# Moving the key decay of the deep tiles from VectorE to GpSimd, and reordering ScalarE's work in the first tile

## The chip, the cores and the metric

The kernel runs on one core of a Trainium2 chip. The metric is the device time of one execution in microseconds (us); the kernel before takes 1520.91 us in the median of three runs (1520.49 to 1521.22). The trace is of one execution that took 1521.33 us, with 1519.5 us between its first and its last instruction.

## The reference

One layer of an encoder with two parallel groups of four heads. A pre-RMSNorm and one input projection (1024 to 4096 columns) feed, per head, a differential attention (two softmaxes over the visible keys, the second subtracted with a factor) and a gated linear recurrence over chunks. A gated merge, an output projection, a residual and a last RMSNorm follow. 2048 prompt frames and 64 sample frames are processed. Cut to what matters here:

```python
scores = einsum('bqhmd,bkhmd->bhmqk', q, k) * SCALE          # attention, two maps m
p = softmax(where(visible, scores + bias, -inf))
a = p[:, :, 0] - lam * p[:, :, 1]
oa = einsum('bhqk,bkhe->bqhe', a, v)

cum = cumsum(log_f)                                          # recurrence
scores = einsum('bhtsd,bhsd->bhts', exp(cum_t - cum_s) * q, k)   # s <= t
o = scores @ v + (q * exp(cum)) @ state
new_state = exp(last) * state + (k * exp(last - cum)).T @ v
```

## The kernel before, in words

The work is cut by head (h = 0 to 3) and, inside a head, by tile t: 16 tiles of 128 prompt frames and a 17th, the sample tile, of 64 frames. For every tile TensorE (PE) projects the frames (`project`, line 533; the matmuls are line 563): half b = 1 of the columns first (the recurrence's), then half b = 0 (queries, keys, values, gate of the attention), eight steps kt each, three matmuls a step. All matrix products are done on float32 split in a high and a low part. The projection of tile t also carries the work of tile t - 1 between its steps: the attention scores (`qk`, matmuls of line 685, one unit for each chunk of 512 keys and each of the two maps), then, in half 0 before step 2, the recurrence's scores (`rec_scores`, lines 588 and 592), and behind the projection `attend` (transposes of the weights, line 626, and the products with the values, line 635). A tile sees 128 (t + 1) keys, so tiles 0 to 3 have one chunk, 4 to 7 two, 8 to 11 three and 12 to 15 four; the sample tile has one.

Each of the five instruction streams is written out by hand, in order, with semaphores between them; nothing is planned at run time, and the SyncE queue (SP) issues all transfers.

- VectorE (DVE) takes the attention scores out of the two PSUM banks `qkb` (`biased_scores`, line 1153; line 1167 adds the bias and keeps the running maximum). PE may fill a bank again only when it has been read. After the second chunk's scores DVE runs `apply_decay` (line 1193): it copies one column (`total`, line 1196) and multiplies the keys by seven sets of decay factors in one instruction of 128x896 (line 1197, `kl`), which releases PE's `rec_scores`. Then come the scores of the third and fourth chunk, the negative maximum (line 1177), the next tile's first steps (lines 1129 and 1130), `sum_scores` (lines 1091 and 1098: five small additions that read and write SBUF) and `combine` (lines 1187 to 1190: the subtraction of the two softmaxes, one instruction for each chunk, which releases PE's transposes of line 626).
- ScalarE (ACT) copies projections out of PSUM (`recurrence_columns`, `attention_columns`), takes the exponentials (line 913 the softmax, line 922 the decay factors) and in the first head makes the high part of the inputs (`x_high`, line 793) and their sums of squares (`x_square`, line 785).
- GpSimd (POOL) makes the exponents (`exponents`, lines 1391 to 1397, thirteen instructions), the head scales, the decayed queries (`apply_decay`, line 1363; lines 1365 and 1370), the gates (lines 1360 and 1361), in the first head the input scales (`x_scale`, lines 1304 to 1306), and in each sample tile eight pieces of the next head's low weights (`split_weights`, line 1324), which come ahead of that tile's exponents.

In the first head's first tile ACT does, in this order: `recurrence_columns`, `x_high(1)`, `x_square(1)`, `x_square(2)`, `copy_recurrence` (line 882), `attention_columns` (line 832), `copy_qk`. PE's first transposes of queries and keys (lines 664 and 665) wait for the first two copies of `attention_columns`, and everything of tile 1 on PE stands behind them. DVE builds the bias table there (lines 1074 to 1077), POOL makes `x_scale(1)` and then tile 0's exponents.

Of the kernel before, what the change touches and what calls it, by code (L numbers as in the profile page):

```python
# [25 lines left out]
P = 128  # L26
# [10 lines left out]
NT = PT + 1  # L37
SAMPLE = NT - 1
# [4 lines left out]
NS = 2 + len(HALVES)  # L43
# [10 lines left out]
def slot_of(t):  # L54

    return t if t < PT else CACHE_SLOT + 1


def keys_of(t):

    if t < PT:
        return 0, P * (t + 1)
    return CACHE_SLOT * P, PAST + DEC


def chunks_of(t):
    k0, n = keys_of(t)
    return [(k0 + c, min(512, n - c), c) for c in range(0, n, 512)]


def blocks_of(t, c):

    k0, w, _ = chunks_of(t)[c]
    return [(b, (k0 + b) // P, min(P, w - b)) for b in range(0, w, P)]


def slot3(t):

    return 2 if t == SAMPLE else t % 2
# [13 lines left out]
def hi_of(b, kt):  # L93

    return (0 if b else KT) + kt + 1


NCH = sum(len(chunks_of(t)) for t in range(NT))
# [9 lines left out]
def build(nc, x_turned, norm_turned, x_prompt, x_sample, cache_k, cache_v, state_h, w_heads, lambda_qk, subln_g, rec_lb,  # L108
# [3 lines left out]
    ALU, ACT, AX = mybir.AluOpType, mybir.ActivationFunctionType, mybir.AxisListType  # L112
    ctx = ExitStack()
    with ctx:
        def sb(name, shape, dt=f32):
            return ctx.enter_context(nc.sbuf_tensor(name, shape, dt))
# [30 lines left out]
        kt_ = sb("kt_", [P, P])  # L147
        dd = sb("dd", [P, NX, P])
        xx = sb("xx", [P, NX, P])
        total = sb("total", [P, 3])  # L150
        kq = sb("kq", [P, 2, NS, P])
        kl = kq[:, 0]
# [21 lines left out]
        def raw_piece(weights, b, kt):  # L174
# [65 lines left out]
        S = {name: ctx.enter_context(nc.semaphore(name)) for name in list(PER) + [  # L240
            "w_lo_vec", "w_lo_pool", "x_in0", "x_in1", "gains_in", "const_in", *(f"raw_in{b}{kt}" for b in range(2) for kt in range(KT)), "xs_out0",
            "xs_out1", "xs_out2", "xr_in0", "xr_in1", "xr_in2", "y_out0", "y_out1", "mixin0", "mixin1",
            "rowsin0", "rowsin1",
            "xt_in0", "xt_in1", "x_sq", "x_rs", "x_hi", "x_lo", "fo_rs_mean",
            "masks_ready", "table_ready", "lam_dots", "lb_shifted", "setup_exp", "vec_setup", "pool_setup",
            "apart", "f0_t", "f0_hi", "f0_lo", "fo_t", "fo_hi", "fo_lo", "fo_mm", "fo_add", "fo_sq", "fo_rs", "fo_y"]}

        def need(eng, h, name, n):

            eng.wait_ge(S[name], h * PER[name] + (PRIME.get(name, 0) + n))  # L250
# [40 lines left out]
        def at_use(h, t, c):  # L291

            if t < SAMPLE:
                return t_use["at", t, c]
            return T_USES - 1 if isinstance(h, int) and h == HEADS - 1 else T_USES
# [480 lines left out]
        def _(act):  # L776
# [5 lines left out]
            def x_square(t):  # L782

                act.wait_ge(S[f"x_in{t % 2}"], 16 * (t // 2) + 16)
                F(x_rows[t % 2], x_rows[t % 2], ACT.Square, accum_out=xsq[:, t:t + 1]).then_inc(S["x_sq"], 1)
# [10 lines left out]
            def split_weights(h, b, pieces):  # L796

                first = isinstance(h, int) and h < 0
                for kt in pieces:
                    if not first:  # L800
                        if kt < KT - 1:
                            need(act, h, "w_freed", (0 if b else KT - 1) + kt + 1)
                        else:
                            need(act, h, ("proj_done", "proj_b")[b], NT)
                    act.wait_ge(S[f"raw_in{b}{kt}"], (h + 1) * 16 + 16)
                    F(w_hi[:, kt, 512 * b:512 * b + 512], raw_piece(h + 1, b, kt), ACT.Copy).then_inc(S["w_hi_ready"], 1)  # L806
# [25 lines left out]
            def attention_columns(h, t, weights):  # L832
                need(act, h, "proj_done", t + 1)
                pa = pab[:, 0, :]
                scale = xrs[:, t:t + 1]
                need(act, h, f"k_out{t % 2}", 16 * (t // 2))
                F(qn[:, :], pa[:, 0:P], ACT.Copy, scale=scale)
                F(kn[:, t % 2, :], pa[:, P:2 * P], ACT.Copy, scale=scale).then_inc(S["qk_nat"], 1)
                weights(0)
                if t == 0:  # L840
                    need(act, h, "v_out", 0)
                F(vv[:, slot_of(t), :], pa[:, 2 * P:3 * P], ACT.Copy, scale=scale)
                weights(1)
                F(zz[:, 0, :], pa[:, 3 * P:4 * P], ACT.Copy, scale=scale)
                F(ez[:, 0, :], pa[:, 3 * P:4 * P], ACT.Exp, scale=nrs[:, t:t + 1]).then_inc(S["a_evac"], 1)
# [22 lines left out]
            def copy_weights(h, t, chunks):  # L868

                for c in chunks:  # L870
                    u = at_use(h, t, c)
                    w = P * len(blocks_of(t, c))
                    need(act, h, "at_t", at_index[t, c] + 1)
                    F(at[:, u % 2, 0:w], tb[:, u % 2, 0:w], ACT.Copy).then_inc(S["t_evac"], 1)  # L874
# [49 lines left out]
            def head(h, first):  # L924
                chain[0] = 0
                for t in range(NT):
                    before = (h, t - 1) if t > 0 else None if first else (h - 1, SAMPLE)
                    if t == SAMPLE:
                        split_weights(h, 1, range(6))
                    recurrence_columns(h, t)  # L930
                    if first and t == 0:
                        x_high(1)
                        x_square(1)
                    if t == SAMPLE:
                        split_weights(h, 1, (6, 7))
                    if before:
                        softmax_exp(*before)
                    if first and t + 2 < NT:
                        x_square(t + 2)
                    if t == SAMPLE and h == HEADS - 1:  # L940
                        first_hi(0)
                    if before:
                        copy_decayed_keys(*before)
                    if t == 0:
                        need(act, h, "head_set", 1)
                    copy_recurrence(h, t)
                    if t == SAMPLE:
                        split_weights(h, 0, (0, 1))
                    chunks = len(chunks_of(before[1])) if before else 0
                    attention_columns(h, t, lambda c: copy_weights(*before, (c,)) if c < chunks else None)  # L950
                    if t == SAMPLE:
                        for c in range(4):
                            if c >= 2:
                                copy_weights(h, t - 1, (c,))
                            split_weights(h, 0, (2 + c,))
                        if h == HEADS - 1:
                            first_hi(1)
                    elif before:
                        copy_weights(*before, range(2, chunks))
                    copy_qk(h, t)  # L960
                    if before:
                        sum_squares(*before)
                    if t == SAMPLE:
                        split_weights(h, 0, (6, 7))
                    decay_exp(h, t)
                    gate_sigmoids(h, t)
                    if first and t + 2 < NT:
                        x_high(t + 2)
# [38 lines left out]
        def _(dve):  # L1007
            v = nc.vector
            tt, stt, ts = v.tensor_tensor, v.scalar_tensor_tensor, v.tensor_scalar
# [183 lines left out]
            def apply_decay(h, t):  # L1193
                at_last = P - 1 if t < PT else DEC - 1
                need(dve, h, "decay_ready", t + 1)
                v.tensor_copy(total[:, slot3(t):slot3(t) + 1], xx[:, NX - 1, at_last:at_last + 1])
                tt(kl[:, :, :], kt_[:, :].unsqueeze(1).to_broadcast([P, NS, P]), xx[:, 0:NS, :], ALU.mult  # L1197
                   ).then_inc(S["k_decayed"], 1)

            def head(h, first):  # L1200
                chain[0] = 0 if first else -2
# [84 lines left out]
        def _(pool):  # L1286
            g = nc.gpsimd
# [75 lines left out]
            def apply_decay(h, t):  # L1363
                need(pool, h, "decay_ready", t + 1)
                g.tensor_tensor(ql[:, 0:2 * P].rearrange("p (l c) -> p l c", l=2),
                                qt[:, :].unsqueeze(1).to_broadcast([P, 2, P]), xx[:, NX - 2:NX, :], ALU.mult)
                for j, s in enumerate(HALVES):
                    late = 2 * P + HP * j
                    halves = [a.rearrange("p (b a r) -> p b a r", a=2, r=s)[:, :, 1, :] for a in (qt[:, :], xx[:, 2 + j, :])]
                    last = g.tensor_tensor(ql[:, late:late + HP].rearrange("p (b r) -> p b r", r=s), *halves, ALU.mult)  # L1370
                last.then_inc(S["q_decayed"], 1)

            def head_scales(h, t, body):

# [80 lines left out]
```

## Time and profile before

| | us |
|---|---|
| median of three runs (lowest, highest) | 1520.91 (1520.49, 1521.22) |
| the profiled execution's own time | 1521.33 |
| its span | 1519.5 |
| PE at work | 1480.6 |
| ACT at work | 988.6 |
| DVE at work | 886.8 |
| POOL at work | 687.2 |
| mean granted TensorE clock | 0.996 |

An engine is at work when one of its instructions runs; a matmul's end is modelled. In a row of the timeline the first number is the start in us from the start of the span, the second the time that the merged instructions took together; behind them stand engine, line, operation, what is written and read, the shape and how many were merged. In square brackets stand the idle time of the engine before the row and what ended it.

### The profile page before, as it was taken

Reading aid. Unit: us, or ns where it says so; the run is one execution under the profiler, and the core shown is the slowest. Engines: PE = TensorE matmul, PEld = TensorE weight load, DVE = VectorE, ACT = ScalarE, POOL = GpSimd, SP = SyncE. Lnnn points to the kernel's source line nnn. Section 1 sums busy time; section 2 is a strip of 40 time slices with the busy share of each in tenths; the row PEclk is TensorE's granted clock in tenths of the full one; section 3 lists DMA queues with packets and bytes.
Section 4 is the critical chain, followed back from the end, with each engine's and each line's share of the span. In section 5 each row is a group of like instructions: output and inputs, shape, how many; then the busy total and the mean of one; then the engine's idle time right before and its main releaser. Section 6 shows DMA issues by size and latency. Waiting matters only on the chain.

```text
span 1519.5 us, 26587 instructions
## 1 busy us (share of the span) xinstructions
PE 1480.6 (97%) x8212; PEld 1253.4 (82%) x8212; DVE 886.8 (58%) x2588; ACT 988.6 (65%) x2721; POOL 687.2 (45%) x1775
## 2 busy tenths in 40 slices
PE   7999999999999999999999999999999999999997
PEld 6788888877888888878888888778888888888886
DVE  6766667675555556575455566754555566732332
ACT  7888888786666666776666666866666767611211
POOL 5665554466454443575544443665544335500000
PEclk9999999999999999999999999999999999999999
DMA  7543333141432222214322222124322221243332
GB/s 288 189 152 127 126 126 123 62 176 50 158 129 70 70 71 66 62 48 162 130 70 70 71 70 66 65 64 144 129 71 70 70 67 41 84 156 134 124 124 69
DMA packets 75713, 157.32 MB, mean 104 GB/s; under 512 B 8576, under 2 KB 45824, under 8 KB 66880
## 3 DMA queue, kind: packets, MB, share of 16 engines
q1 hardware_dynamic: 75584, 155.75, 29.8%
q8 instruction: 63, 1.03, 0.3%
q14 instruction: 66, 0.54, 0.1%
HBM read 111.16 MB, written 44.56 MB: 102 GB/s over the span
## 4 chain that ended last, share of the span: by engine, by line
PE 83%; DVE 8%; ACT 3%; issue 3%; POOL 1%; SPq 1%; DMA 0%; DVEq 0%; POOLq 0%; ACTq 0%
PE pab L563 39%; PE qkb L685 8%; PE oar L635 8%; PE qkb L750 6%; PE pab L750 6%; PE qkb L592 4%; PE tb L626 4%; DVE scores L1167 2%; DVE masked L1098 1%; DVE kq L1197 1%; PE qkb L588 1%; PE oar L608 1%; PE oar L607 1%; PE oar L605 1%; PE tb L737 1%
## 5 line engine op out<-in xcount | busy, mean ns | idle before, releaser
L563 PE MATMUL pab<-w_hi,xr 128*128 128x512 f32 x2176 | 780.9, 402 | 0.5 <-POOL w_lo L1324 0.4
L563 PEld LDWEIGHTS pab<-w_hi,xr 128*128 128x128 f32 x2176 | 410.9, 189 | 80.5 <-ACT w_hi L806 0.9
L563 PE MATMUL pab<-w_lo,xr 128*128 128x512 f32 x1088 | 425.7, 391 | 0.0
L1391 POOL TENSOR_TENSOR dd<-dd 128x64 f32<-128x64 f32 x340 | 106.3, 313 | 505.1 <-DVE dd L1150 505.1
L563 PEld LDWEIGHTS pab<-w_lo,xr 128*128 128x128 f32 x1088 | 206.0, 189 | 33.3
L1118 DVE TENSOR_TENSOR q<-tb,q 64x128 fp32r<-64x128 f32 x136 | 39.3, 289 | 286.7 <-ACT kp L893 285.7
L685 PE MATMUL qkb<-kp,q 128*128 128x512 f32 (+3 forms) x656 | 186.1, 365 | 7.5 <-DVE mxs L1167 5.8
L913 ACT ACTIVATE scores<-scores,nmx 128x128 f32<-128x128 f32 (+16 forms) x136 | 156.6, 1160 | 13.7 <-DVE nmx L1177 13.7
L685 PEld LDWEIGHTS qkb<-kp,q 128*128 128x128 f32 x656 | 118.5, 188 | 48.0 <-issue 15.4
L635 PE MATMUL oar<-vv,at 128*128 128x128 f32 x1104 | 152.4, 277 | 0.0
L853 ACT ACTIVATE fb<-pab,nrs 128x256 f32<-128x256 f32 x68 | 32.3, 475 | 180.1 <-PE pab L563 180.1
L635 PEld LDWEIGHTS oar<-vv,at 128*128 128x128 f32 x1104 | 136.4, 192 | 2.6 <-ACT at L874 0.7
L1167 DVE CUSTOM_DVE_ANT_0 scores<-qkb,bias,mxs 128x512 f32<-128x512 f32 (+2 forms) x192 | 121.5, 646 | 12.2 <-DVE mxs L1167 5.4
L1167 DVE CUSTOM_DVE_ANT_0 scores<-qkb,bias 128x512 f32<-128x512 f32 (+4 forms) x136 | 84.7, 625 | 71.6 <-PE qkb L685 71.5
L1392 POOL TENSOR_TENSOR dd<-dd 128x64 f32<-128x64 f32 x340 | 104.6, 308 | 0.0
L874 ACT ACTIVATE at<-tb 128x512 f32<-128x512 f32 (+3 forms) x164 | 87.8, 535 | 24.3 <-PE tb L626 23.9
L1370 POOL TENSOR_TENSOR kq<-qt,xx 128x64 f32<-128x64 f32 x340 | 102.6, 335 | 0.0
L1190 DVE SCALAR_TENSOR_TENSOR scores<-scores,cneg 128x512 f32<-128x512 f32 (+4 forms) x164 | 100.6, 662 | 2.4
L1098 DVE TENSOR_TENSOR masked<-masked 128x64 f32<-128x64 f32 x340 | 89.0, 262 | 11.8 <-DVE masked L1091 0.2
L903 ACT ACTIVATE q<-tb 64x128 fp32r<-64x128 f32 x272 | 74.0, 272 | 28.3 <-PE tb L665 25.6
L626 PE MATMUL tb<-ident,scores 128*128 128x128 f32 x552 | 81.5, 274 | 6.4 <-DVE scores L1190 5.6
L1197 DVE TENSOR_TENSOR kq<-kt_,xx 128x896 f32<-128x896 f32 x68 | 85.4, 1256 | 0.0
(158 smaller groups left out, 2721.6 us busy)
## 6 DMA issues: line engine op xcount, KB each, us to landing
xr<-xs SPq DMA_DIRECT2D x51, 1024.0 KB, 5.3
xs<-xr SPq DMA_DIRECT2D x17, 1024.0 KB, 3.9
w_raw<-in_w_heads SPq DMA_DIRECT2D x48, 256.0 KB, 6.1
w_raw<-in_x_turned SPq DMA_DIRECT2D x17, 512.0 KB, 4.5
mix<-mx SPq DMA_DIRECT2D x68, 128.0 KB, 2.2
xr<-mix SPq DMA_DIRECT2D x17, 512.0 KB, 5.1
w_raw<-in_x_prompt SPq DMA_DIRECT2D x16, 512.0 KB, 3.9
scores<-in_x_prompt SPq DMA_DIRECT2D x16, 512.0 KB, 4.5
```

The lines of the kernel that those rows point to most:

```text
L563: last = mm(pab[:, b, :], x, w[:, kt, 512 * b:512 * b + 512], start=(kt == 0 and part == 0 and w is w_hi), stop=(kt == KT - 1 and part == 1))
L626: last = tr(tb[0:n, u % 2, b:b + P], scores[:, 0, chunks[c][2] + b:chunks[c][2] + b + n], ident[:, :])
L635: last = mm(oar[:, 0, 0:VD], at[0:n, u % 2, b:b + P], vv[0:n, slot, :], start=(c == 0 and j == 0), stop=(c == len(chunks) - 1 and j == len ...
L685: last = mm(qkb[:, u % 2, 0:w], q2[:, m, part, :], kp[:, m, k0:k0 + w], start=(part == 0), stop=(part == 1))
L750: last = mm(bank[:, b, :], x, w[:, kt, 512 * b:512 * b + 512], start=(kt == 0 and part == 0 and w is w_hi), stop=(kt == KT - 1 and part == 1))
L913: last = F(scores[:, m, 0:n], scores[:, m, 0:n], ACT.Exp, bias=nmx[:, m:m + 1], scale=SCALE, accum_out=sums[:, m:m + 1])
L1098: summed = tt(late, late, level, ALU.add)
L1167: v.tensor_tensor_reduce(out=scores[:, m, off:off + w], in0=qkb[:, u % 2, 0:w], in1=bias[:, zero + off:zero + off + w], scale=1.0, scalar= ...
L1190: stt(scores[:, 0, off:off + w], scores[:, 1, off:off + w], cneg[:, 0:1], scores[:, 0, off:off + w], ALU.mult, ALU.add).then_inc(S["combin ...
L1370: last = g.tensor_tensor(ql[:, late:late + HP].rearrange("p (b r) -> p b r", r=s), *halves, ALU.mult)
L1391: g.tensor_tensor(o[:, :, 0, :], ref, c[:, :, 0, :], sub)
L1392: g.tensor_tensor(o[:, :, 1, :], c[:, :, 1, :], ref, sub)
```

## The change

Two edits. First, for prompt tiles with three or more chunks (t = 8 to 15, in each of the four heads) the multiplication of the keys is taken out of VectorE's `apply_decay` and put into GpSimd's, behind the queries and ahead of the gates; VectorE keeps the copy of `total`. Second, in the first head's first tile ScalarE's `attention_columns` goes ahead of `copy_recurrence`, and the two `x_square` go behind it.

```diff
+def by_pool(t):
+
+    return t < SAMPLE and len(chunks_of(t)) >= 3
...
                     recurrence_columns(h, t)
                     if first and t == 0:
                         x_high(1)
-                        x_square(1)
+                        attention_columns(h, t, lambda c: None)
...
-                    if first and t + 2 < NT:
+                    if first and 0 < t < NT - 2:
                         x_square(t + 2)
...
-                    attention_columns(h, t, lambda c: copy_weights(*before, (c,)) if c < chunks else None)
+                    if first and t == 0:
+                        x_square(1)
+                        x_square(2)
+                    else:
+                        attention_columns(h, t, lambda c: copy_weights(*before, (c,)) if c < chunks else None)
...
                 v.tensor_copy(total[:, slot3(t):slot3(t) + 1], xx[:, NX - 1, at_last:at_last + 1])
-                tt(kl[:, :, :], kt_[:, :].unsqueeze(1).to_broadcast([P, NS, P]), xx[:, 0:NS, :], ALU.mult
-                   ).then_inc(S["k_decayed"], 1)
+                if not by_pool(t):
+                    tt(kl[:, :, :], kt_[:, :].unsqueeze(1).to_broadcast([P, NS, P]), xx[:, 0:NS, :], ALU.mult
+                       ).then_inc(S["k_decayed"], 1)
...
                 last.then_inc(S["q_decayed"], 1)
+                if by_pool(t):
+                    g.tensor_tensor(kl[:, :, :], kt_[:, :].unsqueeze(1).to_broadcast([P, NS, P]), xx[:, 0:NS, :], ALU.mult
+                                    ).then_inc(S["k_decayed"], 1)
```

## Rows read from the trace of the kernel before

**Rows 1.** The page, part 1: busy time, share of the span, instructions

```profile
PE 1480.6 (97%) x8212; PEld 1253.4 (82%) x8212; DVE 886.8 (58%) x2588; ACT 988.6 (65%) x2721; POOL 687.2 (45%) x1775
```

**Rows 2.** Waits of PE: us in total, times, longest us

```profile
PE qkb L685 <- DVE mxs L1167: 5.8, 12, 1.0
PE tb L626 <- DVE scores L1190: 5.6, 4, 1.5
```

**Rows 3.** Single lines: duration in ns (min/median/max), first and last start, form

```profile
L1197 DVE TENSOR_TENSOR kq<-kt_,xx x68: 1070/1082/2152, 37.9 to 1311.4; 128x896 f32<-128x896 f32 x68
...
L1324 POOL TENSOR_TENSOR w_lo<-w_raw,w_hi x32: 1273/1293/2132, 320.8 to 1296.5; 128x512 fp32r<-128x512 f32 x32
...
L1098 DVE TENSOR_TENSOR masked<-masked x340: 224/225/1220, 43.7 to 1319.8; 128x64 f32<-128x64 f32 x170
```

**Rows 4.** Timeline, head 3, tile 12: PE's and DVE's last scores

```profile
1220.56 0.62 PE L685 MATMUL qkb<-kp,q 128*128 128x512 f32 x2
...
1221.54 0.74 DVE L1167 CUSTOM_DVE_ANT_0 scores<-qkb,bias,mxs 128x512 f32<-128x512 f32 x1
...
1222.44 0.41 PE L685 MATMUL qkb<-kp,q 128*128 128x128 f32 x2 [0.26 <-DVE mxs L1167]
```

**Rows 5.** Timeline, head 3, tile 15: from POOL's weight pieces to PE's transposes

```profile
1286.88 10.91 POOL L1324 TENSOR_TENSOR w_lo<-w_raw,w_hi 128x512 fp32r<-128x512 f32 x8
...
1289.93 1.38 PE L685 MATMUL qkb<-kp,q 128*128 128x512 f32 x4 [0.98 <-DVE mxs L1167]
...
1293.51 1.85 DVE L1098 TENSOR_TENSOR masked<-masked 128x64 f32<-128x64 f32 x2
...
1295.66 2.46 DVE L1098 TENSOR_TENSOR masked<-masked 128x64 f32<-128x64 f32 x3
...
1298.49 2.74 DVE L1190 SCALAR_TENSOR_TENSOR scores<-scores,cneg 128x512 f32<-128x512 f32 x4
...
1299.39 1.29 PE L626 MATMUL tb<-ident,scores 128*128 128x128 f32 x8 [1.06 <-DVE scores L1190]
```

**Rows 6.** Timeline, head 0, tile 0: ACT, POOL, DVE and PE

```profile
24.54 2.18 DVE L1022 SCALAR_TENSOR_TENSOR xr<-w_raw,gn,xr 128x128 fp32r<-128x128 f32 x8
...
25.83 1.05 ACT L785 ACTIVATE w_raw<-w_raw 128x1024 f32<-128x1024 f32 x1
...
27.07 0.19 POOL L1304 TENSOR_SCALAR xms<-xsq 128x1 f32<-128x1 f32 x1 [3.16 <-ACT w_raw L785]
...
29.43 0.45 PE L664 MATMUL tb<-ident,qn 128*128 128x128 f32 x1 [4.14 <-ACT kn L838]
...
30.55 2.29 DVE L1076 SCALAR_TENSOR_TENSOR bias<-bias 128x2048 f32<-128x2048 f32 x1
...
30.63 2.36 POOL L1391 TENSOR_TENSOR dd<-dd 128x64 f32<-128x64 f32 x1
...
32.96 0.29 POOL L1392 TENSOR_TENSOR dd<-dd 128x64 f32<-128x64 f32 x1
...
35.92 1.17 ACT L922 ACTIVATE xx<-dd 128x1152 f32<-128x1152 f32 x1 [4.10 <-POOL dd L1397]
...
37.85 2.44 POOL L1370 TENSOR_TENSOR kq<-qt,xx 128x64 f32<-128x64 f32 x5
...
39.05 3.48 DVE L1022 SCALAR_TENSOR_TENSOR xr<-w_raw,gn,xr 128x128 fp32r<-128x128 f32 x8
...
40.39 0.46 PE L588 MATMUL qkb<-kq 128*128 128x128 f32 x2 [0.62 <-issue]
```

**Rows 7.** Windows: busy us of each engine, then PEclk (granted clock), DMA share, GB/s

```profile
28.30:35.00 6.70, 5.57 (x14) 4.45 (x15) 5.26 (x9) 3.39 (x14) 5.68 (x11) 0.50 0.74 251
...
331.70:333.30 1.60, 0.07 (x1) 0.03 (x1) 1.50 (x6) 1.57 (x5) 0.00 (x1) 1.00 0.00 0
...
1510.50:1513.00 2.50, 0.09 (x1) 0.00 (x0) 1.23 (x1) 1.11 (x2) 0.00 (x0) 1.00 0.00 0
1513.10:1515.00 1.90, 0.00 (x0) 0.00 (x0) 0.92 (x1) 0.00 (x0) 0.73 (x2) 0.50 0.00 0
```

## The prediction

> **What bounds the kernel now.** I read the page's busy times first: PE works 1480.6 of 1519.5 us [rows 1], so a gain can only come out of the 38.9 us in which PE stands still. The waits of PE come second. The change aims at the one on VectorE's score reads, 5.8 us in 12 waits, and next to it stands one on VectorE's subtraction, 5.6 us in 4 waits, one for each head [rows 2]. Third, the timelines of three places: tile 12, where the short last chunk waits for a score read [rows 4]; tile 15, where PE first waits 0.98 us for a score read and then 1.06 us for the subtraction [rows 5]; and the first tile, where PE stands 4.14 us and, eleven us later, another 0.62 us [rows 6]. About 0.2% (3.0 us) is what a measurement of this kernel can tell from no change.
>
> **The moved multiplication: its price.** On VectorE it takes 1.082 us [rows 3], and the scores of the third chunk stand behind it. On GpSimd the trace doesn't show a 128x896 product. The nearest row is its 128x512 subtraction, 1.293 us in the median [rows 3]. A wider product isn't cheaper than that, and at the same rate for each element it takes 1.293 x 896 / 512 = 2.26 us. I take 2.2 us; the ends for the range are 1.3 and 2.6. PE isn't held by it: the two gate products stand between the queries' decay and the row at 1286.88 [rows 5], so the keys would be ready before 1287.6, some 2 us ahead of where VectorE delivers them in that tile (its product takes the row's maximum of 2.15 us there). The gates end 2.2 us later; ScalarE's next gate copies come later still, so that costs nothing, and if that cover were gone ScalarE would be late by the difference.
>
> **Tiles 12 to 14.** The reads of the third chunk no longer start a microsecond late. What is late next is PE itself: the second unit of the third chunk ends at 1220.56 + 0.62 = 1221.18. PE followed 0.16 us behind a read (1221.54 + 0.74 = 1222.28, PE at 1222.44); with the same hand-over each way the read would run from 1221.34 to 1222.08 and PE go on at 1222.24 in place of 1222.44 [rows 4]. That is 0.2 us of a stall of 0.4, for the short chunk can't be hidden under the read ahead of it. Three tiles in four heads: 12 x 0.2 = **2.4 us gained**. Bounds: 0, and the 12 waits less tile 15's four, 5.8 - 4 x 0.98 = 1.9, with as much again in the queue's own delays, say 4. Tiles 8 to 11 have no such wait, so nothing.
>
> **Tile 15.** Here VectorE's product is blocked to 2.15 us by GpSimd's weight piece beside it [rows 3], and PE's wait of 0.98 us [rows 5] would go, about 1.0 us. What is late next is the subtraction that releases PE's transposes, and GpSimd decides when it can run. VectorE's small additions take 0.225 us alone but 1.85 us for two and 2.46 us for three while the weight pieces run [rows 3, 5]: each waits for a whole piece to end. The eight pieces end at 1286.88 + 10.91 = 1297.79, and the subtraction starts 0.7 us later, at 1298.49. After the change the pieces start 2.2 us later and lose the one blocking (2.13 - 1.29 = 0.84): they end at about 1299.15, one every 1.26 us. The additions, one microsecond earlier at 1292.4, fall into the third piece; one addition passes at the end of each of pieces three to seven, so the fifth, free in the row, is held too and ends at about 1298.0. The factor and the first subtraction then meet piece eight. The subtraction also reads two SBUF tiles; the nearest row for such an instruction beside GpSimd is the input split of line 1022, 2.18 us for eight alone and 3.48 us with GpSimd's products beside them [rows 6]. So the first 0.69 us subtraction (2.74 / 4) ends between 1299.4 and 1299.9, in the row at 1299.18: 0.2 to 0.75 us later. I take 0.5: the microsecond gained at the score read is waited out at the transposes, and half a microsecond more. Four heads: **2.0 us lost**, with -4.0 (all of the freed wait kept) and +3.0 as ends.
>
> The Trainium skill has a rule that speaks against this change: by "SBUF — State Buffer" (two separate sides) a GpSimd instruction and a VectorE instruction with two SBUF inputs shut each other out for the whole of the one that came first. By it the tiny factor ahead of the subtraction waits as well, the loss is the upper 0.75 us, and this term would be 3.0 us in place of 2.0. The stretched additions [rows 5] agree; no row shows the subtraction itself beside GpSimd.
>
> **The first tile.** The attention's copies would start where the first square does, at 25.83. The two squares (2.1 us) and the recurrence's copies (an estimated 0.7 us, what is left) that stood ahead of them go behind, so PE's transposes start at about 26.6 in place of 29.43 [rows 6]. But PE is released in tile 1 by GpSimd's decayed queries, done at 37.85 + 2.44 = 40.29, and after 0.62 us of waiting starts at 40.39. That product hangs on ScalarE's exponential at 35.92, which waited 4.10 us for GpSimd's exponents. So the end of this stretch is set by the exponents. They stand behind the input scale of tile 1, which waits for the square (27.07); with the square two us later it starts at about 29.1 and runs into VectorE's bias step of 2.29 us, beside which even a 128x64 step took 2.36 us in place of 0.29 [rows 6]. The bias step itself comes some 0.8 us earlier, as the recurrence's copies do, and ends at about 32.0. From there the rest of the scale and thirteen exponent steps (ten of them from 32.96 to 35.9 in the row) end at about 36.3, 0.4 us later than before: **0.4 us lost**, between 0.6 gained (the wait at 40.39) and 0.7 lost. The 4.14 us at the start only move to two later waits of PE. SP's row load behind the second square comes at most two us later; its rows are squared in tile 1, after the wait that ends at 40.39: nothing.
>
> **The clock.** After PE's 4.14 us wait the granted clock was 0.50 from 28.3 to 35.0 us, with 5.57 us of PE work in it; behind the last matmul it was still 1.00 after 2.5 us without one and 0.50 from 1513.1 on; in tile 15's present wait it stayed at 1.00 [rows 7]. The longer wait for the subtraction comes to 1.06 + 1.0 + 0.5 = 2.6 us in head 3 and up to 1.5 + 1.0 + 0.5 = 3.0 us in the others [rows 2, 5]. These lie nearest to the rows in which the clock fell to 1.2 GHz, and a shift of a few tenths decides. A fall costs between 0 and 5.57 / 2 = 2.8 us, since half-speed work takes twice its time; nothing covers the products with the values right behind that wait, so I take 1.7. With two of the four: **3.4 us lost** (0 to 11).
>
> **Sum.** -2.4 + 2.0 + 0.4 + 3.4 = +3.4 us on the profiled execution's own 1521.33 us, 1524.7. That execution lies 0.42 us above the median, so the median should be **1524.3 us**, 0.22% slower than 1520.91.
>
> **Rivals.** *The clock holds* (chance 0.30): everything as above, but tile 15's wait stays short of a fall. For it: the present wait leaves the clock alone. Against it: the new one is twice as long. It gives -2.4 + 2.0 + 0.4 = 0, 1520.9 us, no change. *The subtraction isn't pushed back* (0.22): VectorE gets between the weight pieces, or GpSimd's product is near its 1.3 us, the additions pass one piece earlier, and PE keeps what it gains at the score reads. For it: the subtraction's own kind of instruction is seen beside GpSimd only in the first tiles. Against it: the blocked additions, in the same place of every head. It gives -2.4 - 4.0 + 0.4 = -6.0, 1514.9 us, or -3 us, 1518, where only part is kept: faster, and the point from which it decides is the third weight piece ending after, not before, the first addition. *The first tile keeps its gain* (0.06): the exponents come no later and PE takes over 2.7 of its 4.14 us. Against it: the 0.62 us wait shows that PE was early anyway. It gives 3.4 - 0.4 - 2.7 = +0.3, 1521.2 us. The forecast keeps 0.42. That the change doesn't do what it says is no case: the keys' product has one place in each stream.
>
> **Chances and range.** Slower by over 0.2%: 0.42, the forecast. Within 0.2%: 0.36, the first and third rival. Faster by over 0.2%: 0.22. The likeliest case's own range is 1522 to 1530. The range over the cases goes from 1515.5, with most of the second rival inside, to 1529.5, three falls of the clock at nearly their full price.
>
> **What would show it.** Right: the product on GpSimd at 2.1 to 2.4 us, PE's wait for score reads in tile 15 gone, the wait for the subtraction at 2.5 us or more in every head, the last weight piece over a microsecond later, and windows behind tile 15 with a granted clock of 0.50. In the first tile PE's first transposes at 26.6, and its recurrence scores still at 40.4 to 41. Wrong: the subtraction starting before the last piece ends, or the waits of rows 2 both shrinking; then the kernel is faster. A clock of 1.00 behind all four waits gives no change.

## The result and the profile after

The changed kernel takes 1530.26 us in the median of four runs (1530.17 to 1532.63), against 1520.95 for the kernel before on the same chip: a difference of 9.3 us. The ratio, estimated over all the runs and not from the two medians, is 1.0066, interval 1.0054 to 1.0077. The kernel is slower and lies 0.8 us above the upper end of the predicted range. The profiled execution is the longest of the four (1532.63 us, span 1530.7), 11.2 us of span over the profiled one before; the sums below are of these two executions. Of the other three, some 2.4 us shorter, there is no trace.

The page, part 1 (answers to [rows 1]), and the waits of PE: us in total, times, longest (to [rows 2]):

```profile
PE 1486.1 (97%) x8212; PEld 1262.2 (82%) x8212; DVE 866.7 (57%) x2556; ACT 987.9 (65%) x2721; POOL 742.8 (49%) x1807
```

```profile
PE tb L631 <- DVE scores L1199: 13.5, 7, 3.6
...
PE qkb L593 <- issue: 3.6, 3, 3.3
...
PE qkb L690 <- DVE mxs L1176: 1.9, 8, 0.3
```

The wait that the change aims at has gone from 5.8 to 1.9 us. All of that is tile 15's wait, which is gone in the four heads; the eight waits in tiles 12 and 13 are as long as before (0.28 us in the row of tile 12 below, 0.26 before) and only come earlier. The wait beside it, for the subtraction, has gone from 5.6 to 13.5. PE also works 5.5 us longer on the same 8212 instructions: a lower granted clock, not more work.

Single lines, duration in ns (min/median/max), answer to [rows 3]:

```profile
L1383 POOL TENSOR_TENSOR kq<-kt_,xx x32: 2116/2125/2142, 175.1 to 1294.3; 128x896 f32<-128x896 f32 x32
...
L1107 DVE TENSOR_TENSOR masked<-masked x340: 224/226/1224, 43.9 to 1331.1; 128x64 f32<-128x64 f32 x170
...
L1197 DVE SCALAR_TENSOR_TENSOR cneg<-sums,rsum,lam x68: 219/220/1047, 45.5 to 1326.5; 128x1 f32<-128x1 f32 x68
```

The moved product takes 2.13 us on GpSimd (the first row). The timeline of head 3, tile 12 (to [rows 4]):

```profile
1230.67 0.75 DVE L1176 CUSTOM_DVE_ANT_0 scores<-qkb,bias,mxs 128x512 f32<-128x512 f32 x1 [0.37 <-PE qkb L690]
...
1230.97 0.33 PE L690 MATMUL qkb<-kp,q 128*128 128x128 f32 x2
1231.58 0.41 PE L690 MATMUL qkb<-kp,q 128*128 128x128 f32 x2 [0.28 <-DVE mxs L1176]
```

VectorE is now early and waits for PE (0.37), and the short chunk waits 0.28 us for the read ahead of it. Head 3, tile 15 (to [rows 5]):

```profile
1294.33 2.14 POOL L1383 TENSOR_TENSOR kq<-kt_,xx 128x896 f32<-128x896 f32 x1
...
1297.80 1.30 PE L690 MATMUL qkb<-kp,q 128*128 128x512 f32 x4
...
1297.94 10.06 POOL L1334 TENSOR_TENSOR w_lo<-w_raw,w_hi 128x512 fp32r<-128x512 f32 x8
...
1301.27 1.84 DVE L1107 TENSOR_TENSOR masked<-masked 128x64 f32<-128x64 f32 x2
...
1303.41 3.45 DVE L1107 TENSOR_TENSOR masked<-masked 128x64 f32<-128x64 f32 x3
...
1306.98 1.05 DVE L1197 SCALAR_TENSOR_TENSOR cneg<-sums,rsum,lam 128x1 f32<-128x1 f32 x1
1308.06 2.74 DVE L1199 SCALAR_TENSOR_TENSOR scores<-scores,cneg 128x512 f32<-128x512 f32 x4
...
1308.96 1.29 PE L631 MATMUL tb<-ident,scores 128*128 128x128 f32 x8 [2.83 <-DVE scores L1199]
...
1311.22 1.91 PE L640 MATMUL oar<-vv,at 128*128 128x128 f32 x8
```

PE's score wait is gone (the row at 1297.80 has none). The eight pieces end at 1308.0; all five additions and the factor behind them are held by pieces (3.45 us for three additions, 1.05 for a factor of 0.22), and the subtraction starts the moment the last piece is done. (In head 1 the factor is free, 0.22 us, and only the additions are held.) PE waits 2.83 us, and its products with the values take 1.91 us in place of 1.06, the row of the kernel before:

```profile
1301.19 1.06 PE L635 MATMUL oar<-vv,at 128*128 128x128 f32 x8
```

The windows say why (columns as in [rows 7]):

```profile
40.60:47.20 6.60, 6.57 (x22) 5.81 (x23) 4.73 (x16) 4.32 (x14) 2.44 (x5) 0.50 0.39 159
336.00:337.30 1.30, 0.70 (x5) 0.52 (x6) 1.30 (x3) 0.07 (x1) 0.00 (x0) 1.00 0.00 0
337.50:340.70 3.20, 3.20 (x17) 3.20 (x16) 3.20 (x7) 2.74 (x7) 0.67 (x2) 0.50 0.03 8
661.80:665.00 3.20, 3.20 (x17) 3.20 (x17) 3.20 (x6) 2.35 (x7) 0.95 (x1) 0.50 0.04 10
986.10:989.30 3.20, 3.20 (x17) 3.20 (x17) 2.81 (x6) 2.00 (x6) 1.50 (x3) 0.50 0.09 21
1310.30:1313.50 3.20, 3.20 (x17) 3.20 (x16) 3.20 (x7) 2.22 (x6) 0.48 (x1) 0.50 0.06 16
```

Behind tile 15 of all four heads PE works at 1.2 GHz (granted clock 0.50) for 3.4 us; the windows lie inside these stretches. Such a stretch is called a fall of the clock below. The first window is new as well: a fall of 6.8 us in the first tile. Its timeline (to [rows 6]):

```profile
26.35 0.30 PE L669 MATMUL tb<-ident,qn 128*128 128x128 f32 x1 [1.30 <-ACT kn L843]
...
28.87 0.57 POOL L1314 TENSOR_SCALAR xms<-xsq 128x1 f32<-128x1 f32 x1 [5.20 <-ACT w_raw L790]
29.43 2.29 DVE L1085 SCALAR_TENSOR_TENSOR bias<-bias 128x2048 f32<-128x2048 f32 x1
29.52 2.62 POOL L1315 TENSOR_TENSOR xrs<-xms,half 128x1 f32<-128x1 f32 x1
...
33.25 0.41 PE L690 MATMUL qkb<-kp,q 128*128 128x128 f32 x2 [1.39 <-DVE q L1127]
...
36.13 1.17 ACT L927 ACTIVATE xx<-dd 128x1152 f32<-128x1152 f32 x1 [4.75 <-POOL dd L1410]
...
40.63 0.77 PE L593 MATMUL qkb<-kq 128*128 128x128 f32 x2 [3.27 <-issue]
41.19 2.23 PE L597 MATMUL qkb<-kq 128*128 128x64 f32 x10
```

PE starts its transposes 3.1 us earlier and is stopped twice, the second time for 3.27 us, and behind that wait its clock falls. Tile 1's recurrence scores then start 3.4 us later; first the kernel before, then the changed one:

```profile
55.67 0.49 PE L588 MATMUL qkb<-kq 128*128 128x128 f32 x2 [0.40 <-DVE kq L1197]
```

```profile
59.03 0.49 PE L593 MATMUL qkb<-kq 128*128 128x128 f32 x2 [0.38 <-DVE kq L1207]
```

Shifts of the same matmuls (the recurrence's scores and the first transposes of each tile) between the two traces split the 11.2 us, up to rounding: first tile +3.4; tiles 12 to 14 of four heads -2.0; tile 15's later transposes +2.6 (0.54, 0.89, 0.54, 0.66); half speed behind them +6.6 (1.62 to 1.69 in each head); and +0.7 in tile 2 of head 3, which is taken up at the end.

### The profile page after: what moved, and what is told of

Same layout as the page of the kernel before. It is cut to its first block, busy times and chain, and to the rows that moved or that the text cites. A ratio compares the mean times of both kernels' runs of the same rounds, so it can differ in the third digit from the quotient of the medians.

```text
span 1530.7 us, 26587 instructions
## 1 busy us (share of the span) xinstructions
PE 1486.1 (97%) x8212; PEld 1262.2 (82%) x8212; DVE 866.7 (57%) x2556; ACT 987.9 (65%) x2721; POOL 742.8 (49%) x1807
## 4 chain that ended last, share of the span: by engine, by line
PE 85%; DVE 7%; ACT 3%; issue 2%; POOL 2%; SPq 1%; DMA 0%; DVEq 0%; POOLq 0%; ACTq 0%
PE pab L568 40%; PE qkb L690 9%; PE oar L640 8%; PE qkb L755 6%; PE pab L755 6%; PE qkb L597 4%; PE tb L631 4%; DVE masked L1107 2%; DVE scores L1176 1%; DVE kq L1207 1%; PE qkb L593 1%; PE oar L613 1%; PE oar L612 1%; PE oar L610 1%; PE tb L742 1%
## 5 line engine op out<-in xcount | busy, mean ns | idle before, releaser
L1404 POOL TENSOR_TENSOR dd<-dd 128x64 f32<-128x64 f32 x340 | 103.2, 303 | 451.6 <-DVE dd L1159 451.6
L640 PE MATMUL oar<-vv,at 128*128 128x128 f32 x1104 | 156.0, 282 | 0.0
L640 PEld LDWEIGHTS oar<-vv,at 128*128 128x128 f32 x1104 | 140.2, 196 | 2.5 <-ACT at L879 0.7
L1405 POOL TENSOR_TENSOR dd<-dd 128x64 f32<-128x64 f32 x340 | 104.5, 307 | 0.0
L1107 DVE TENSOR_TENSOR masked<-masked 128x64 f32<-128x64 f32 x340 | 92.8, 273 | 11.7
L631 PE MATMUL tb<-ident,scores 128*128 128x128 f32 x552 | 82.8, 277 | 13.9 <-DVE scores L1199 13.5
L631 PEld LDWEIGHTS tb<-ident,scores 128*128 128x128 f32 x552 | 66.0, 143 | 27.4 <-issue 20.4
```

Of the source, the lines that this page charges most:

```text
L631: last = tr(tb[0:n, u % 2, b:b + P], scores[:, 0, chunks[c][2] + b:chunks[c][2] + b + n], ident[:, :])
L640: last = mm(oar[:, 0, 0:VD], at[0:n, u % 2, b:b + P], vv[0:n, slot, :], start=(c == 0 and j == 0), stop=(c == len(chunks) - 1 and j == len ...
L1107: summed = tt(late, late, level, ALU.add)
L1404: g.tensor_tensor(o[:, :, 0, :], ref, c[:, :, 0, :], sub)
L1405: g.tensor_tensor(o[:, :, 1, :], c[:, :, 1, :], ref, sub)
```

## The experiments

In all kernels, "old first tile" means ScalarE's order of before. Spare products write a bank of PSUM that is written again before anything reads it. Medians are against runs of the kernel before on the same chip (1520.62 for e1 to e4, 1521.01 for e5 to e8, 1520.84 for e9 to e11, 1520.58 for e12); these differ by up to 0.4 us, and so much of a difference between kernels of two groups says nothing. The shifts given are of the profiled execution alone.

| kernel | median | ratio, interval | span of the profiled execution |
|---|---|---|---|
| e1 keys only | 1526.90 | 1.0041 (1.0027 to 1.0055) | 1525.0 |
| e2 first tile only | 1524.17 | 1.0016 (1.0006 to 1.0025) | 1522.6 |
| e3 keys, tiles 8 to 14 | 1519.35 | 0.9992 (0.9982 to 1.0001) | 1520.1 |
| e4 as e1, tile 15's wait filled | 1521.92 | 1.0009 (0.9999 to 1.0019) | 1520.5 |
| e5 as e2, wait filled | 1522.03 | 1.0008 (0.9999 to 1.0018) | 1519.8 |
| e6 keys, tile 15 only | 1528.64 | 1.0051 (1.0034 to 1.0067) | 1526.6 |
| e7 as e3, tile 15's wait filled | 1519.31 | 0.9987 (0.9978 to 0.9997) | 1519.3 |
| e8 two pieces behind the subtraction | 1524.80 | 1.0025 (1.0015 to 1.0035) | 1522.0 |
| e9 two pieces behind the exponents | 1527.37 | 1.0041 (1.0028 to 1.0055) | 1523.8 |
| e10 as e9, tile 15's wait filled | 1524.67 | 1.0031 (1.0020 to 1.0042) | 1522.8 |
| e11 as e9, keys as before | 1526.63 | 1.0039 (1.0025 to 1.0053) | 1524.7 |
| e12 two pieces on VectorE | 1517.49 | 0.9986 (0.9976 to 0.9997) | 1521.6 |

**The two edits apart: e1 and e2.** e1 has the keys' edit with the old first tile; e2 has the new first tile and leaves the keys on VectorE:

```diff
 def by_pool(t):
-    return t < SAMPLE and len(chunks_of(t)) >= 3
+    return False
```

> The keys' edit alone, the first tile as before. If both edits cost as the two traces read (the first tile 3.4 us, by the start of PE's recurrence scores of tile 1; the rest in the sample tiles), this run is about 3.4 us faster than the changed kernel and 7 to 8 us slower than the kernel before (ratio 1.005), with four stretches of 3.4 us at half clock, one behind tile 15 of each head. Rival: the first tile only shifts the clock's phase and the keys cost everything; then this run is as slow as the changed kernel, some 9 to 11 us over the kernel before.

> The reordered first tile alone. Theory: PE's first wait is moved to a later wait of about 3.3 us for the decayed queries, the clock falls behind it and PE, now the bound, does tile 1 at half speed: 3 to 3.5 us slower than the kernel before, nothing different after tile 1. Rival: the reorder gains what it takes from the first wait (about 2.8 us faster), or changes nothing within 0.5 us because the exponents set the end.

e1 lies 6.3 us over the kernel before and 3.4 under the changed one; e2 lies 3.6 over the kernel before. The two nearly add up to the 9.3. In e1's trace the clock falls behind tile 15 of heads 1 to 3 and not of head 0 (3.30 us of waiting there), three falls where four were expected. e2 has the same 3.24 us wait at 40.6 us and the same 6.8 us at 0.50 as the changed kernel, and nothing behind it. Six of its ten executions take 1524.1 to 1524.9 us and four 1520.9 to 1521.4: a step of 3 us, the size of that stretch at half speed; the shorter four have no trace, so that they lack the fall is not shown.

**Which tile loses: e3 and e6.** e3 keeps tile 15 on VectorE, e6 moves tile 15 alone, both with the old first tile:

```diff
-    return t < SAMPLE and len(chunks_of(t)) >= 3
+    return 8 <= t < PT - 1        # e3
+    return t == PT - 1            # e6
```

> Keys moved in tiles 8 to 14 alone, tile 15's product back on VectorE, the first tile as before. Theory: the whole loss of the keys' edit sits in tile 15, where GpSimd's weight pieces follow; without it 1.9 to 2.2 us of gain in tiles 12 to 14 are left, the clock stays at full behind tile 15: 0.1% faster than the kernel before. Rival: GpSimd's product costs in every tile (gates late, ScalarE late); then this run is no faster than the kernel before.

> Only tile 15's keys go to GpSimd, in each head; tiles 8 to 14 and the first tile as in the kernel before. Theory (all of the loss behind the first tile sits in tile 15: 0.54 to 0.89 us for each head's later subtraction, 2.6 in all, and 1.65 for each fall of the clock behind it, three or four of them): 2.6 + 5.0 to 6.6 = 7.6 to 9.2 us over the kernel before, span 1527 to 1528.7, and about 2 us over the kernel with the keys of tiles 8 to 15. Rival (GpSimd, busier in all the deep tiles, delays tile 15 by its own backlog): with seven tiles of eight taken back the loss shrinks to under 4 us.

e6 loses 7.6 us in the median, 7.1 in span: 2.5 at the four subtractions and about 1.5 for each of three falls. Tile 15 alone is worse than tiles 8 to 15 together (e1). Its waits of PE show the one on the subtraction, as in the changed kernel:

```profile
PE tb L631 <- DVE scores L1195: 13.2, 6, 3.5
```

e3 gains 1.8 us in tiles 12 to 14, and its profiled execution gives most of it back: the clock falls once, in head 1, behind a wait of 1.73 us. That a backlog of GpSimd from the tiles before causes tile 15's loss is thereby refuted.

**Is it the clock? e4.** e1 with 13 spare products (11 in the last head) ahead of tile 15's first transposes:

```diff
+                if t == SAMPLE - 1:
+                    for part in range(2):
+                        need(pe, h, "qk_free", qk_use["rec", t, part] + 1)
+                    for _ in range(13 if h < HEADS - 1 else 13 - 2):
+                        mm(qkb[:, 0, 0:P], ones[:, :], ones[:, :], start=True, stop=True)
```

> The keys' edit alone, with 13 spare matmuls (11 in the last head) ahead of tile 15's first transposes, where PE would stand still; their results are overwritten unread. Theory: the clock stays at full behind tile 15 and the run is 6 to 7 us faster than the keys' edit without them, near 0 to +1 us of the kernel before; PE's wait for the subtraction is as long as before, filled. Rival: the time is lost in the lock between GpSimd and VectorE alone; then the filling changes nothing, and the run stays 7 to 8 us over the kernel before.

Timeline of e4 in head 0, and its windows:

```profile
329.73 3.06 PE L627 MATMUL qkb<-ones 128*128 128x128 f32 x26
...
333.24 1.29 PE L636 MATMUL tb<-ident,scores 128*128 128x128 f32 x8 [0.44 <-DVE scores L1200]
...
335.04 1.06 PE L645 MATMUL oar<-vv,at 128*128 128x128 f32 x8
```

```profile
327.20:333.20 6.00, 5.60 (x40) 4.92 (x38) 5.83 (x9) 4.20 (x10) 5.09 (x5) 1.00 0.01 3
333.24:340.00 6.76, 6.72 (x58) 6.52 (x59) 5.26 (x9) 5.97 (x15) 3.30 (x8) 1.00 0.25 75
```

The subtraction is as late as in e1, only PE works while it waits; the clock stays at 1.00 in all four heads, the products with the values are back at 1.06 us, and the kernel is 5.0 us faster than e1 (6 to 7 were expected, with four falls). So 5.0 of e1's 6.3 us were the clock. What is left, 1.3 in the median and 1.0 in span, is about the later subtraction (2.3) and 0.7 us in tile 2 of head 3, which e4 has as well, less the 2.0 of tiles 12 to 14.

**The first tile's clock: e5.** e2 with 14 spare products ahead of the first tile's recurrence scores:

```diff
+                if h == 0 and t == 0:
+                    u = qk_use["rec", t, 0]
+                    need(pe, h, "qk_free", u - 1)
+                    for _ in range(14):
+                        mm(qkb[:, u % 2, 0:P], ones[:, :], ones[:, :], start=True, stop=True)
```

> The first tile's reorder alone, with 14 spare products of 128x128 on PE ahead of the recurrence's scores of the first tile (into the bank that the scores then overwrite), so that PE works through most of its 3.3 us wait at 40.6 us. Theory (the reorder costs only the clock behind that wait): the granted clock stays at 1.00 from 40.5 us on, the 3.3 us that the reorder alone showed in tile 1 shrink to 0 to 0.6, span 1519.3 to 1520.0, no change. Rival (the exponents themselves are later and push tile 1): the wait is filled, but tile 1's recurrence scores stay 3 us late, span about 1522.5. The first fall of the kernel before, behind its 4.14 us wait at 25 us, is gone here too: if that had cost anything, the kernel would come out up to 2 us under the kernel before, 1518.

```profile
37.09 3.29 PE L591 MATMUL qkb<-ones 128*128 128x128 f32 x28
40.53 0.46 PE L598 MATMUL qkb<-kq 128*128 128x128 f32 x2 [0.15 <-issue]
```

The recurrence's scores start at 40.53 as before (40.39), tile 1 is 0.18 us late in place of 3.3, and the span is 1519.8: in this execution the reorder by itself is worth nothing, and all it cost was the clock. Two of its ten executions still take 1524.0 us; there is no trace of these.

That half-speed work behind PE's earlier wait of 4.14 us costs nothing is shown by e6 and e7, whose first tile is that of the kernel before. There the fall behind this wait lasts 3.4 us in place of 6.8, PE gets on sooner and then waits 1.80 and 1.95 us in place of 0.62, and the recurrence's scores start at nearly the same time as in the kernel before (40.39); e6, then e7:

```profile
40.08 0.46 PE L593 MATMUL qkb<-kq 128*128 128x128 f32 x2 [1.80 <-issue]
```

```profile
40.17 0.46 PE L593 MATMUL qkb<-kq 128*128 128x128 f32 x2 [1.95 <-issue]
```

**Without tile 15's loss: e7.** e3 with 5 spare products (3 in the last head) in the place of e4's.

> Keys on GpSimd in tiles 8 to 14 alone, first tile as before, and 5 spare products (3 in the last head) on PE ahead of tile 15's first transposes, inside its wait of 1.1 to 1.5 us for the subtraction. Theory (tiles 12 to 14 gain 2.0 to 2.2 us; the one fall seen without the spare products came from that wait, which is now mostly worked through): no fall of the clock behind tile 15, span 1517.3 to 1518, 2 us under the kernel before. Rival (the fall in head 1 had another cause, as it came behind a short wait): a fall stays in one head, span 1519 to 1520.

No fall behind tile 15 now. The span misses the expectation (1519.3, not 1517.3 to 1518), for in this execution the clock fell at 42.1 us, behind the wait of 1.95 us in the untouched first tile, and cost 1.6. The median is 1.7 us under the kernel before; e3's is 1.3 under its own, so whether the spare products help isn't shown.

**Is it GpSimd's pieces that hold the subtraction? e8, e9, e11.** In heads 0 to 2 the last two of the eight pieces move: in e8 behind VectorE's subtraction (a wait), in e9 behind the sample tile's exponents; e11 is e9 with all keys on VectorE. In these heads VectorE's running sum also goes ahead of its own pieces; in the last head, where nothing is moved, tile 15's keys stay on VectorE. Of e9's diff, the lines that move the pieces:

```diff
...
-                        split_weights(h, 1, range(KT))
+                        split_weights(h, 1, range(6) if h < HEADS - 1 else range(KT))
                     exponents(h, t)
+                    if t == SAMPLE and h < HEADS - 1:
+                        split_weights(h, 1, (6, 7))
```

> Keys on GpSimd in tiles 8 to 15 (in the last head 8 to 14), first tile as before. In heads 0 to 2 the last two of GpSimd's eight weight pieces wait until VectorE has subtracted tile 15's softmaxes, and VectorE's running sum for the sample tile goes ahead of its own first two pieces. Theory (the pieces beside VectorE's additions and factor are what pushes the subtraction back): pieces 0 to 5 end about 2.5 us before the eighth did, the fifth addition passes at about the end of ScalarE's exponentials, the first subtraction ends some 0.9 us before that of the kernel before, PE's wait is 1.5 to 1.9 us, the clock holds, and the span is 2.0 (tiles 12 to 14) + 3 x 0.9 = 4.7 us under the kernel before, 1514.8; with the clock falling behind one of the waits 1516.5. Rival (the subtraction is late for another reason, as ScalarE's exponentials): PE's waits in tile 15 stay at 2.7 to 3.6 us, the clock falls in two or three heads, and the span is 1522 to 1525.

> Keys on GpSimd in tiles 8 to 15 (in the last head 8 to 14), first tile as before; in heads 0 to 2 GpSimd's last two weight pieces go behind the sample tile's exponents instead of ahead of them, and VectorE's running sum goes ahead of its own pieces. In the kernel that let them wait for the subtraction, the subtraction came about a microsecond earlier than before, as the theory has it, but the two pieces (3.0 us) pushed the exponents back and PE stood 2.7 us at the sample tile's recurrence scores. Theory: with the pieces behind the exponents the microsecond is kept: in tile 15 of heads 0 to 2 PE's first transposes 0.9 to 1.1 us earlier than before, no wait of over 1 us at the sample tile, no fall of the clock in heads 0 to 2, span 2.0 + 3.0 = 5.0 us under the kernel before, 1514.5, and 1516 with one fall somewhere. Rival (the pieces behind the exponents push the decayed queries instead): PE waits 1 to 2 us at the sample tile's recurrence scores, span 1517 to 1520.

> Only the move of GpSimd's last two pieces (and of VectorE's running sum) in heads 0 to 2; all keys stay on VectorE. Theory (the additions are held by the pieces in the kernel before as well): the subtraction comes earlier by up to 1.1 us, bounded by the end of ScalarE's exponentials, but VectorE's product and the score reads stay where they are, so PE gains 0.5 to 1.1 us in each of three heads: span 1516.2 to 1518, 1.5 to 3.3 us under the kernel before. Rival (in the kernel before the exponentials, and not the pieces, end last): no change, 1519.5, and then the gain of the kernel with both edits comes from the keys alone.

Timeline of e11, head 1, tile 15 and the sample tile:

```profile
647.05 1.37 PE L690 MATMUL qkb<-kp,q 128*128 128x512 f32 x4 [0.94 <-DVE mxs L1172]
...
652.79 0.74 DVE L1103 TENSOR_TENSOR masked<-masked 128x64 f32<-128x64 f32 x3
654.03 0.17 DVE L1192 RECIPROCAL rsum<-sums 128x2 f32<-128x2 f32 x1 [0.49 <-ACT scores L918]
...
655.38 1.29 PE L631 MATMUL tb<-ident,scores 128*128 128x128 f32 x8 [0.37 <-DVE scores L1195]
...
663.50 2.54 POOL L1330 TENSOR_TENSOR w_lo<-w_raw,w_hi 128x512 fp32r<-128x512 f32 x2
...
672.08 0.46 PE L593 MATMUL qkb<-kq 128*128 128x128 f32 x2 [2.59 <-POOL kq L1376]
```

In tile 15 the theory holds in all three: with six pieces in place of eight the transposes start 1.0 to 1.3 us earlier in each of the three heads. In e11 the last three additions take 0.74 us, and what ends last is ScalarE's exponentials (the wait of 0.49 us); in e8 and e9, where the keys push the pieces back, these additions still take 2.46 us, but the factor and the subtraction behind them are free. As kernels they fail: in both places tried on GpSimd the two pieces stand in front of the sample tile's decayed queries, PE waits 2.6 to 2.8 us there, and the clock falls behind most of these waits (all three in e11). The expected spans (1514.5 to 1518) are missed by 7 to 9 us; e9's rival was right in kind, and too low in its price.

**e10**, e9 with 5 spare products in tile 15 (3 in the last head), was to show whether that wait matters.

> The kernel with the last two pieces behind the exponents, and 5 spare products (3 in the last head) on PE inside tile 15's wait for the subtraction. Theory: if that wait of about 1.5 us sometimes lets the clock fall, the spare products take this away: the median is equal to the kernel without them, or up to 1 us lower, and its executions spread less. Rival (the wait is short enough that the clock holds without them): the same time within 0.3 us.

It is 2.7 us under e9, more than either theory gave. e9's trace has a fall of 6.8 us behind the sample tile of head 0; e10's has none in that head, and 3.4 us in the two others. Which of the sample tiles' waits brings a fall thus changes with work that PE does a tile earlier, or from one execution to the next; this run can't tell which.

**A version that beats both: e12.** GpSimd makes six pieces, and VectorE the other two, behind its subtraction and running sum (the lines that add them):

```diff
...
                     accumulate_decay(h, t)
+                    if t == SAMPLE and h < HEADS - 1:
+                        split_weights(h, 1, (6, 7))
...
```

> Keys on GpSimd in tiles 8 to 15 (in the last head 8 to 14), first tile as before; in heads 0 to 2 GpSimd makes only the first six weight pieces, ahead of the sample tile's exponents, and VectorE makes the last two, behind its subtraction and its running sum and ahead of its own eight. Theory: the subtraction comes 1.0 to 1.2 us earlier than before, as in the three kernels with the last two pieces moved, and GpSimd has nothing new between that tile's exponents and its decayed queries, which made PE wait 2.6 to 2.8 us in those; so PE's wait at the sample tile's recurrence scores is under 1 us, the clock holds in heads 0 to 2, and the span is 1.5 to 2.0 (tiles 12 to 14) and 3 x 1.1 under the kernel before: 1514.2 to 1515, or 1516 to 1517 with one fall. Rival (VectorE's ten pieces in a row hold GpSimd's exponents by as much as GpSimd's own two did): PE still waits 1.5 us or more there, the clock falls in some heads, and the span is 1519 to 1523.

The median is 1517.49 us, 3.1 under the kernel before and 12.8 under the changed one. The interval of the ratio (0.9976 to 0.9997) lies below 1, barely. Eight of the twelve executions take 1517.0 to 1518.1 us, two 1519.2, and two 1523.4 and 1527.0. The profiled one is the 1523.4; its timeline in head 1, and its windows behind the sample tiles of heads 0 and 2:

```profile
655.02 1.29 PE L633 MATMUL tb<-ident,scores 128*128 128x128 f32 x8 [1.46 <-DVE scores L1197]
657.27 4.27 POOL L1404 TENSOR_TENSOR dd<-dd 128x64 f32<-128x64 f32 x1 [3.86 <-DVE dd L1157]
...
670.89 0.46 PE L595 MATMUL qkb<-kq 128*128 128x128 f32 x2 [1.81 <-issue]
```

```profile
347.10:353.70 6.60, 6.60 (x23) 5.63 (x22) 2.92 (x12) 1.65 (x7) 0.88 (x2) 0.50 0.05 12
992.20:998.80 6.60, 6.60 (x23) 5.70 (x23) 2.93 (x12) 1.75 (x7) 1.05 (x2) 0.50 0.06 18
```

The rival was half right: GpSimd's first exponent, 0.29 us alone, is held for 4.27 us by VectorE's pieces, and PE waits 1.8 us at the sample tile. In this execution the clock fell behind that wait in two heads, about 3 us each by the shifts; without them its span would be 1515 to 1516, like those of the eight shortest executions (1515.0 to 1516.2) and near the expected 1514.2 to 1515.

## Why the prediction was wrong

**The product's price** was right: 2.13 us, 2.2 taken.

**Tiles 12 to 14** were right: 2.0 us gained, 2.4 taken, and in tile 12 of head 3 PE comes 0.14 us earlier where 0.2 were forecast; e3 (1.8) and e7 (1.7) show the gain alone.

**Tile 15** was right in its mechanism and nearly in its size. The score wait went; all five additions were held by pieces, and the first subtraction started behind piece eight: 0.5 us for each head taken, 0.54 to 0.89 measured, 2.6 in place of 2.0. The trace shows the factor held for 1.05 us, in three of the four heads. The rule of the Trainium skill that was weighed there ("SBUF — State Buffer", two separate sides) agrees with that row, and the term that it gave, 3.0, was the nearer of the two. e8, e9 and e11 show that it is the pieces: two fewer, and the subtraction comes over a microsecond earlier.

**The first tile** was right up to the wait. PE's transposes came at 26.35 (26.6 forecast), the input scale ran into the bias step (2.62 us for a 128x1 step), ScalarE's exponential came 0.2 us later, the recurrence's scores at 40.63 (40.4 to 41 forecast). The step that failed is the sentence after it: *"The 4.14 us at the start only move to two later waits of PE."* They are not equal. The old wait was followed by half-speed work that ended in another wait, for the exponents, so it cost nothing (e6 and e7); the new one stands directly in front of tile 1, and its half-speed work ends in PE's own next step. The term was 3.4 us, not 0.4; e5 shows that 3.1 of it are the clock.

**The clock** is the step that made the number wrong. *"With two of the four: 3.4 us lost"*: the price of one fall was right (1.7 taken, 1.62 to 1.69 measured), though no row gave more than its bounds, 0 and 2.8. The count was wrong: four in tile 15, and a fifth in the first tile that was not counted at all. The waits were forecast at 2.6 to 3.0 us and came to 2.83 to 3.65. That "a shift of a few tenths decides" isn't borne out either: a wait of 3.30 us brought no fall (e1), one of 1.73 did (e3). e4 and e5 show the clock as the cause of 5.0 and about 3 us by taking it away while the waits stay. Had both been priced in every place, the same sum gives -2.4 + 2.0 + 3.4 + 4 x 1.7 = +9.8 us, 1530.7. That this is so near the median of 1530.26 is in part luck: the five falls are those of the longest execution, and the 0.7 us in tile 2 of head 3 are in no term.

**Rivals.** "The clock holds" and "the subtraction isn't pushed back" are both refuted by the changed kernel's trace; "the first tile keeps its gain" as well. The range's upper end, three falls, was two short of the five in that trace.

## What to carry to other kernels

A microsecond taken from an engine that is not the bound only counts if what is late next comes earlier too; here the next thing (the subtraction) was moved the other way by the same edit. When waits of PE merge, price the clock behind the merged wait at every place where it occurs, and ask whether the half-speed work is followed by another wait (in the first tile before, it then cost nothing) or by more PE work (then it counted). A few spare products in a wait tell in one run whether its cost is the wait or the clock.

## What the runs showed of the hardware that was not expected

A wait's length does not decide alone whether the clock falls. Counted over the profiles: of 12 waits of 2.8 to 3.7 us behind tile 15 (the changed kernel, e1, e6) 10 brought a fall, and two, of 3.27 and 3.30 us, did not; of 12 waits of 2.6 to 2.8 us at the sample tile (e8 to e11) nine; of three of 1.8 us there (e12) two; of the waits of 1.0 to 1.8 us for tile 15's subtraction one (e3, 1.73 us). In the first tile one of 1.95 us did (e7) and one of 1.80 did not (e6). Some falls last 3.4 us and cost 1.5 to 1.7, others 6.8 and cost about 3, and executions of one kernel differ by 3 to 10 us (e2, e12), though only the profiled ones show their falls.

VectorE and GpSimd hold each other in both directions: a 128x1 step of GpSimd took 2.62 us beside VectorE's bias step of 2.29 and 0.56 in the next tile; a 128x64 one took 4.27 in place of 0.29 beside a row of seven of VectorE's pieces (4.28 us in e12, head 1). It did not get in between them, while VectorE's additions pass one behind each of GpSimd's pieces. None of the orders tried had a free place for the pieces in the sample tile: each moved the wait elsewhere.

Open stays the 0.7 us in tile 2 of head 3: PE waits 0.83 to 0.87 us there for VectorE's keys in the profiles of the changed kernel, e1, e4, e8, e9 and e10 and 0.16 before, with the same instructions in that tile. In the changed kernel's trace the delay arises just ahead of the keys: VectorE's second score read starts 0.55 us after PE's matmuls (0.19 before), and the negative maximum, now beside a GpSimd product, takes 0.54 us (0.22 before). Why the read starts late is not shown; no run was made for it.
